# Windowed attention of an encoder layer on eight cores: heads one after the other, or two side by side in halves of TensorE's array

**Profiler page.** One profiled execution on the slowest core, in us unless ns is written; L12 is line 12 of the kernel. 1 busy time (PEld: TensorE's weight loads), 2 busy tenths in 40 slices (PEclk: granted clock), 3 DMA queues, 4 the chain that ended last, 5 costly groups with the idle time before them and its releaser, 6 DMA issues.

```text
span 801.0 us, 9882 instructions; the slowest of 8 cores (787.1 to 801.0 us)
## 1 busy us (share of the span) xinstructions
PE 708.2 (88%) x3866; PEld 597.6 (75%) x3866; DVE 383.5 (48%) x610; ACT 347.6 (43%) x609; POOL 379.0 (47%) x173
## 2 busy tenths in 40 slices
PE   0449979788999999999999999799999999999970
PEld 0246867676977899776676777599999999877750
DVE  2838999884110910003477522856566566200061
ACT  1545867674325353116355423255555555422200
POOL 1537788774532454321000034057777777755510
PEclk9959998897999999996599999899999999999995
DMA  7470110041352222312343150244444444443201
GB/s 177 163 210 1 70 71 1 0 139 37 111 172 80 79 79 81 110 46 83 106 142 95 31 176 27 80 144 135 143 141 136 145 142 132 148 132 126 85 10 61
DMA packets 25153, 81.01 MB, mean 101 GB/s; under 512 B 3440, under 2 KB 4080, under 8 KB 25106
## 3 DMA queue, kind: packets, MB, share of 16 engines
q1 hardware_dynamic: 25106, 80.37, 31.8%
HBM read 76.14 MB, written 2.81 MB: 99 GB/s over the span
## 4 chain that ended last, share of the span: by engine, by line
PE 74%; DVE 9%; SPq 5%; ACT 3%; issue 3%; DMA 2%; POOLq 0%; POOL 0%; DVEq 0%; ACTq 0%
PE ps L104 19%; PE ps L106 19%; PE ps L105 19%; PE ps L1429 4%; PE ps L1455 4%; PE ps L1442 2%; SPq L395 2%; DMA conv<-in_conv 2%; DVE kx_area L899 2%; DVE stats L853 1%; PE ps L1236 1%; PE ps L1237 1%; PE ps L1476 1%; DVE mid L943 1%; PE ps L1415 1%
## 5 line engine op out<-in xcount | busy, mean ns | idle before, releaser
L380 POOL TENSOR_TENSOR w_split<-w_raw,w_split 128x1024 fp32r<-128x1024 f32 x94 | 226.6, 2415 | 194.0 <-ACT w_split L373 194.0
L373 ACT ACTIVATE w_split<-w_raw 128x1024 fp32r<-128x1024 f32 x94 | 99.2, 1055 | 116.8 <-PE ps L106 103.2
L104 PE MATMUL ps<-mid_r,w_split 128*128 128x344 f32 x352 | 113.1, 321 | 2.8 <-DVE mid_r L1171 2.8
L105 PE MATMUL ps<-mid_r,w_split 128*128 128x344 f32 x352 | 112.7, 320 | 0.0
L106 PE MATMUL ps<-mid_r,w_split 128*128 128x344 f32 x352 | 112.6, 320 | 0.0
L104 PE MATMUL ps<-w_split,big_r 128*128 128x512 f32 (+2 forms) x260 | 103.6, 399 | 2.0 <-POOL w_split L380 1.6
L106 PE MATMUL ps<-w_split,big_r 128*128 128x512 f32 (+2 forms) x260 | 102.4, 394 | 0.0
L105 PE MATMUL ps<-w_split,big_r 128*128 128x512 f32 (+2 forms) x260 | 102.2, 393 | 0.0
L104 PEld LDWEIGHTS ps<-mid_r,w_split 128*128 128x128 f32 x352 | 66.6, 189 | 3.1 <-DVE mid_r L1171 3.1
L105 PEld LDWEIGHTS ps<-mid_r,w_split 128*128 128x128 f32 x352 | 66.5, 189 | 0.0
L106 PEld LDWEIGHTS ps<-mid_r,w_split 128*128 128x128 f32 x352 | 66.5, 189 | 0.0
(11 more groups left out here) (196 smaller groups left out, 1414.8 us busy)
## 6 DMA issues: line engine op xcount, KB each, us to landing
w_raw<-in_w_units SPq DMA_DIRECT2D x100, 512.0 KB, 3.4
big<-in_bias SPq DMA_DIRECT2D x24, 304.0 KB, 2.9
big<-in_x_remote SPq DMA_DIRECT2D x9, 456.0 KB
w_split_x<-in_x_window SPq DMA_DIRECT2D x6, 512.0 KB, 14.7
vg_area<-in_x_remote SPq DMA_DIRECT2D x6, 456.0 KB
qk_area<-vg_area SPq DMA_DIRECT2D x4, 344.0 KB, 5.2
gains<-in_ln_g SPq DMA_DIRECT2D x2, 512.0 KB, 5.0
gains<-in_ln_b SPq DMA_DIRECT2D x2, 512.0 KB, 5.8
```

The costliest lines, as they stand in the source:

```text
L104: pe.matmul(out, lh, rh, start=first, stop=False)
L105: pe.matmul(out, lh, rl, start=False, stop=False)
L373: act.activation(w_of(n)[0], raw[:, n % RAW, :], ACT.Copy).then_inc(w_hi, 1)
L380: pool.tensor_tensor(lo, raw[:, n % RAW, :], hi.bitcast(F32), ALU.subtract).then_inc(w_lo, 1)
```

**Starting point.**

| what | value |
|---|---|
| device time, median of 3 runs | 797.72 us (795.01 to 801.2) |
| the profiled execution's own span (slowest core, core 7) | 801.0 us |
| spans of the other seven cores | 787.1 to 797.2 us |
| PE (TensorE) busy over the span | 708.2 us, 88% |
| DVE (VectorE) / ACT (ScalarE) / POOL busy | 383.5 / 347.6 / 379.0 us |
| chain of work that ended last, share of TensorE | 74% |
| attention on core 7, first scores to last weighing | 371.8 to 457.9 us |
| granted TensorE clock, 370 to 395 us / 400 to 490 us | 0.50 / 1.00 of 2.4 GHz |

**Task.**

```python
def neighbourhood_attention(q, k, v, rpb):          # 8 heads of 64, a window of 8 x 16 positions
    ...
    s = jnp.einsum('bhrnqd,bhrnkcd->bhrnqkc', qh, kg).astype(jnp.float32) * (NA_DH ** -0.5)
    s = s + bias.astype(jnp.float32)[None]
    s = jnp.where(col_in[None, None, None, :, :, None, :], s, -jnp.inf)
    p = jax.nn.softmax(s, axis=(-2, -1))
    o = jnp.einsum('bhrnqkc,bhrnkcd->bhrnqd', p.astype(v.dtype), vg)
    ...

proj = x @ w_in[l]
o_gla = gla_mixer(gq, gk, gv, gg, glr, ...)         # its chunk states run in a chain: s = d_c * s + u_c
o_na = neighbourhood_attention(nq, nk, nv, na_rpb[l])
mix = jnp.concatenate([o_gla, o_na], axis=-1) @ w_out[l]
```

**Modification.** Two heads of a tile make a pair (NP = 12). Scores of the pair are issued in turn on the two row halves, into four banks; weighing alternates between the two column halves, into one bank. The buffers of turned probabilities go from two to four, the bias tiles from three to four. The maximum is taken as a minimum of the negated sum, and exp has scale -1, so that the step that negated the maximum goes away. Each engine's loop goes by pairs; the chain steps are four a pair for ten pairs.

```diff
-BIASES, PROBS = 3, 4
+NP = NJ // 2
+BIASES, PROBS = 4, 4
...
-            per = -(-2 * GLA_H * (NCH - 1) // (NJ - 4))
+            per = -(-2 * GLA_H * (NCH - 1) // (NP - 2))
...
 # ScalarE
-                act.wait_ge(maxed, n + 1)
+                act.wait_ge(biased, n + 1)
                 p_of = s[0:rows, i, 0:KEYS_OF[t]]
-                act.activation(p_of, p_of, ACT.Exp, bias=nmax[0:rows, i:i + 1],
+                act.activation(p_of, p_of, ACT.Exp, bias=nmax[0:rows, i:i + 1], scale=-1.0,
...
-            for n in range(NJ + 4):
-                if n >= 4 and n % 2:
-                    attended_hi(n - 4)
-                if n < NJ:
-                    exponentials(n)
-                if 2 <= n < NJ + 2:
-                    copy_probs(n - 2)
+            for m in range(NP + 2):
+                for n in (2 * m, 2 * m + 1):
+                    if n < NJ:
+                        exponentials(n)
+                for n in (2 * m - 2, 2 * m - 1):
+                    if 0 <= n < NJ:
+                        copy_probs(n)
+                if m >= 2:
+                    attended_hi(m - 2)
...
 # VectorE
-                dve.tensor_tensor_reduce(s[0:rows, i, 0:keys], src, bias[0:rows, n % BIASES, 0:keys], 1.0, LOWEST,
-                                         ALU.add, ALU.max, smax[0:rows, i:i + 1]).then_inc(biased, 1)
+                dve.tensor_tensor_reduce(s[0:rows, i, 0:keys], src, bias[0:rows, n % BIASES, 0:keys], -1.0, -LOWEST,
+                                         ALU.add, ALU.min, nmax[0:rows, i:i + 1]).then_inc(biased, 1)
...
-            for n in range(NJ + 4):
-                if n < NJ:
-                    add_bias(n)
-                if 1 <= n <= NJ:
-                    invert_sum(n - 1)
-                if n < NJ:
-                    negate(n)
-                if 1 <= n <= NJ:
-                    scale(n - 1)
-                if 2 <= n < NJ + 2:
-                    copy_probs(n - 2)
-                if n >= 4 and n % 2:
-                    attended_lo(n - 4)
-                for k in chain_at(n):
+            for m in range(NP + 2):
+                if m < NP:
+                    add_bias(2 * m)
+                    add_bias(2 * m + 1)
+                if 1 <= m <= NP:
+                    copy_probs(m - 1)
+                if m >= NP:
+                    mask(m - NP)
+                steps = chain_at(m)
+                for k in steps[0:2]:
                     chain(k)
-                if n >= NJ + 1 and n < NJ + 3:
-                    mask(n - NJ - 1)
+                if m < NP:
+                    invert_sum(2 * m)
+                    scale(2 * m)
+                for k in steps[2:]:
+                    chain(k)
+                if m >= 2:
+                    attended_lo(m - 2)
+                if m < NP:
+                    invert_sum(2 * m + 1)
+                    scale(2 * m + 1)
...
 # TensorE
+            def scores(m):
...
+                need(pe, biased, 2 * m)
                 for i in range(2):
                     j0, j1 = i * HALF, min((i + 1) * HALF, KEYS_OF[t])
-                    mm = pe.matmul(ps[0:rows, b + i, 0:j1 - j0], lhs, nk[side, h // 2, t * P + j0:t * P + j1], start=True, stop=True)
-                mm.then_inc(s_done, 1)
+                    for side in range(2):
+                        mm = pe.matmul(ps[0:rows, 2 * side + i, 0:j1 - j0], nq[half_of(side), h // 2, own_cols(t)],
+                                       nk[half_of(side), h // 2, t * P + j0:t * P + j1], start=True, stop=True)
+                        if i == 1:
+                            mm.then_inc(s_done[side], 1)
...
-                need(pe, pt_act, n)
-                need(pe, pt_dve, n)
+                need(pe, pt_act, n - 1)
+                if n % 2 == 0:
+                    need(pe, pt_dve, n // 2)
                 for k in range(KT):
                     keys = key_rows(t, k)
+                    bank, at = (4 + n % 2, k * P) if k < 4 else (6, n % 2 * P)
...
+            def weigh(m):
...
+                pe.wait_ge(pt_act, 2 * m + 2)
+                pe.wait_ge(pt_dve, m + 1)
+                need(pe, na_lo, m)
                 for k in range(KT):
                     keys = key_rows(t, k)
-                    mm = pe.matmul(ps[half_of(h % 2), 6 + n // 2 % 2, 0:rows], nv[0:keys, t + k, h * DH:(h + 1) * DH],
-                                   pt[0:keys, n % 2, k, 0:rows], start=k == 0, stop=k == KT - 1)
-                mm.then_inc(pv_done, 1)
+                    for side in range(2):
+                        cols = slice((h + side) * DH, (h + side + 1) * DH)
+                        mm = pe.matmul(ps[half_of(side), 7, 0:rows], nv[0:keys, t + k, cols],
+                                       pt[0:keys, 2 * (m % 2) + side, k, 0:rows], start=k == 0, stop=k == KT - 1)
+                        if k == KT - 1:
+                            mm.then_inc(pv_done[side], 1)
...
             scores(0)
-            scores(1)
-            for n in range(NJ + 2):
...
+            for m in range(NP + 1):
+                if m + 1 < NP:
+                    scores(m + 1)
+                elif m < NP:
+                    pe.wait_ge(biased, NJ)
+                    chunk_scores(0)
+                    chunk_scores(1)
+                if m < NP:
+                    turn_probs(2 * m)
+                    turn_probs(2 * m + 1)
+                if m >= 1:
+                    weigh(m - 1)
```

More of the change, by code:

```diff
@@ L153, in encoder @@
         eps, rms_eps = sb("eps", [P, 1]), sb("rms_eps", [P, 1])
-        smax, nmax, psum_p, pinv = (sb(name, [P, PROBS]) for name in ("smax", "nmax", "psum_p", "pinv"))
+        nmax, psum_p, pinv = (sb(name, [P, PROBS]) for name in ("nmax", "psum_p", "pinv"))
         ss, rms_inv = sb("ss", [P, NTILE, GLA_H]), sb("rms_inv", [P, NTILE, GLA_H])
@@ L211, in encoder @@
         at += PROBS * KEYS
-        pt = cut(big, at, 2, KT, P)
-        at += 2 * KT * P
+        pt = cut(big, at, 4, KT, P)
+        at += 4 * KT * P
         state = cut(big, at, GLA_H, NCH, DV)
@@ L258, in encoder @@
         bias_in = [sem(f"bias_in_{i}") for i in range(BIASES)]
[L259 to L262, removed]
+        s_done = [sem(f"s_done_{side}") for side in range(2)]
+        biased, p_done, inverted, scaled = (sem(n) for n in ("biased", "p_done", "inverted", "scaled"))
+        pv_done = [sem(f"pv_done_{side}") for side in range(2)]
+        t_done, pt_act, pt_dve, na_hi, na_lo = (sem(n) for n in ("t_done", "pt_act", "pt_dve", "na_hi", "na_lo"))
         a_zeroed, a_done, a_masked, o_done = (sem(n) for n in ("a_zeroed", "a_done", "a_masked", "o_done"))
@@ L368, in split_hi @@
             if U_OUT + SLOTS <= n < U_UP:
-                act.wait_ge(pv_done, NJ)
+                for side in range(2):
+                    act.wait_ge(pv_done[side], NP)
             else:
@@ L762, in copy_probs, with attended_hi @@
                 act.wait_ge(t_done, n + 1)
-                need(act, pv_done, n - 1)
+                for side in range(2):
+                    need(act, pv_done[side], n // 2 - 1)
                 rows = TILE[t]
-                act.activation(pt[:, n % 2, 0:4, 0:rows], ps[:, 4, :].rearrange("p (k q) -> p k q", k=4)[:, :, 0:rows],
+                act.activation(pt[:, n % 4, 0:4, 0:rows],
+                               ps[:, 4 + n % 2, :].rearrange("p (k q) -> p k q", k=4)[:, :, 0:rows],
                                ACT.Copy).then_inc(pt_act, 1)
[L768 to L772, removed]
-            for n in range(NJ + 4):
-                if n >= 4 and n % 2:
-                    attended_hi(n - 4)
-                if n < NJ:
-                    exponentials(n)
-                if 2 <= n < NJ + 2:
-                    copy_probs(n - 2)
+            def attended_hi(m):
+                t, h = JOBS[2 * m]
+                for side in range(2):
+                    act.wait_ge(pv_done[side], m + 1)
+                act.activation(mix[:, 0, 4 + h // 2, own_cols(t)], ps[:, 7, 0:TILE[t]], ACT.Copy).then_inc(na_hi, 1)
+            for m in range(NP + 2):
[7 more added lines that the diff above has]
+                    attended_hi(m - 2)
             for n in range(U_OUT + SLOTS, U_UP):
@@ L1013, in add_bias @@
                 rows, i, keys = TILE[t], n % PROBS, KEYS_OF[t]
-                dve.wait_ge(s_done, n + 1)
+                dve.wait_ge(s_done[n % 2], n // 2 + 1)
                 dve.wait_ge(bias_in[n % BIASES], 16 * (n // BIASES + 1))
@@ L1026, in invert_sum @@
                 dve.reciprocal(pinv[0:rows, i:i + 1], psum_p[0:rows, i:i + 1]).then_inc(inverted, 1)
[L1028 to L1032, removed]
             def scale(n):
@@ L1039, in scale, with copy_probs, attended_lo @@
                 dve.tensor_scalar(p_of, p_of, pinv[0:rows, i:i + 1], None, ALU.mult).then_inc(scaled, 1)
-            def copy_probs(n):
-                t, _ = JOBS[n]
+            def copy_probs(m):
+                t, _ = JOBS[2 * m]
                 rows, keys = TILE[t], key_rows(t, KT - 1)
```

(55 more changed lines are left out.)

**Predicted.** TensorE was taken to bind attention before, VectorE after while chain steps last. Savings per pair summed to about 15 us at best; some 6 us kept back for clock left 9 us saved: predicted 789 us, range 775 to 806.

**Outcome.** Faster: a run takes 2.8% less time than it did.

| | before | after |
|---|---|---|
| device time, median | 799.46 us (4 runs, 795.01 to 805.15) | 777.95 us (4 runs, 777.0 to 778.76) |
| ratio of the times | | 0.9716, interval 0.9672 to 0.976 |
| span of the profiled execution | 801.0 us | 777.0 us |
| spans of all cores | 787.1 to 801.0 us | 768.9 to 777.0 us |
| PE / DVE / ACT / POOL busy, slowest core | 708.2 / 383.5 / 347.6 / 379.0 us | 673.5 / 383.5 / 342.9 / 378.1 us |

The kernel is 21.5 us faster, and the time came from attention: what lies behind it takes about as long as before. On six cores the stage shrank from 80.2 to 81.4 us down to 60.3 to 61.5 us. Cores 4 and 7, the slowest of before, had taken 82.9 and 85.9 us, since the clock stood at its lower level for 24 and 31 us there, against 7 to 14 us on the others; they gained 22.8 and 24.7 us.

What follows compares the result with a forecast made beforehand.

Steps and rivals of the forecast that it cites:

- TensorE binds attention before: Attention before the change: TensorE sets the pace, 3.18 us a head with no gap, 6.36 us a pair at full clock.
- Two heads overlap in the array: Scores on row halves, weighing on column halves: TensorE's pair 3.87 us with perfect overlap, about 4.5 us taken.
- the doubt: Weighing in attention: its ten short weight loads will hardly overlap fully, so about 4.5 us a pair, not 3.87.
- VectorE's pair: Attention after the change: VectorE needs 5.2 us a pair, 5.6 with waits between engines, saving about 0.8 us each over ten pairs.
- the two pairs without chain steps: Attention's two pairs in which VectorE has no chain steps: they save more, about 1.5 us each.
- two or three pairs at the low clock: Attention's pairs at the lower clock level, bound by TensorE: they save some 2 us each.
- Some 6 us kept back for gaps that cost clock: Allowance taken off the saving of about 15 us at best, for TensorE gaps that cost clock, leaving 9 us.
- The fear: TensorE idle a fifth of each pair in attention might drop the clock to its lower level, about 7.3 us a pair.
- The slower kernel of 812 us: Attention staying at low clock: twelve pairs 88 us, outputs behind lose 5 us; slower by over 1% had chance 0.19.
- the forecast of 9 us: Whole kernel: 9 us saved, predicted 789 us; faster by over 1% had chance 0.47.

**Why the prediction had the side right and the size less than half.**

The main cause of the measured 21.5 us is the overlap of two heads in the two halves of TensorE's array. In the new kernel with TensorE's order alone put back to one head at a time the kernel took 800.26 us, ratio 0.9991 (0.9967 to 1.0016) to the kernel before. New loops of the other engines, more buffers and the dropped negate gave nothing without it; what the overlap would give inside the old loops was not tried. With it a pair of heads costs TensorE 3.96 us instead of 6.36, VectorE becomes the pace at 4.76 us, and attention takes 61.2 instead of 81.2 us on a typical core. Of these 20.0 us some 1.5 are lost ahead of the first scores, which now wait for the banks of two heads, and 0.8 behind attention; the other 3.8 of the 21.5 us are a matter of the slowest core, told last below.

Point by point:

- TensorE binds attention before, 3.18 us a head, 6.36 a pair: right. Leaving out VectorE's negate alone, in the kernel before, gave a ratio of 0.9974 (0.9944 to 1.0004).
- Two heads overlap in the array, 3.87 us a pair if perfectly, but 4.5 taken because the short weight loads of weighing would not overlap: the overlap was right, the doubt was not. Two heads' 20 weighing records took 1.24 us, exactly what one head's 10 took. This error changed nothing in the sum, as VectorE was held to bind anyway, and it did.
- VectorE's pair, 5.2 us of work plus 0.4 us of waits: this is the step that failed, a term mis-sized by 0.84 us a pair. It measured 4.76 us. Adding mean durations counts the ends twice (a 0.78 us bias step costs 0.71, a 0.54 us scaling 0.45, and so on down the pair). And there were no waits: the exps and copies on ScalarE ran while VectorE did the chain steps that stand between the bias steps and the scalings, which is just what the order of its loop puts there. So a pair of full 128-row heads saves 1.60 us where 0.8 was forecast, twice as much. In the three pairs behind those, where the tiles get shorter, it is 1.1 to 1.5 us.
- About 1.5 us for each of the two pairs without chain steps and 2 us for each of two or three pairs at the low clock: of the right order, though the latter stand in the sum twice, once among the ten with chain steps. The two pairs ahead of the last went from 5.4 to 4.0 us each, the last from 2.6 to 1.9. Up to the last weighing of the first pair, which holds the stretch at the low clock, 4.4 us were saved on a typical core.
- Some 6 us kept back for gaps that cost clock: too much, and the second step that failed. TensorE was busy 3.20 of each 4.00 us and the granted clock stayed at 1.00 on seven of eight cores once it had risen. On one, core 0, it stood at 0.95 from 410 to 415 us and 0.71 from 415 to 420 us, and its attention took 61.5 us instead of 61.2. The fear was not empty: with the negate put back the pair took 5.26 us, TensorE was idle for longer in it, and on seven of eight cores the clock fell once more for 3.4 us; there too attention grew by no more than 0.5 us from it.
- The slower kernel of 812 us: nothing came of it. Nor does it follow from its own terms: twelve pairs of 7.3 us are 88 us, 2 more than the 86.1 us that attention took on that core before, and with 5 us behind it the sum is about 805 us.
- Put at nothing: the start of attention. The new kernel's first scores wait 1.40 us for ScalarE, since they need the banks of both heads, and begin 1.5 us later after the start of the GLA block ahead than on a typical core before.
- Not foreseen: what the slowest core gained. On the two slowest cores of before the clock had fallen about 4 us ahead of the first scores and stayed down for 24 and 31 us; they lost 1.6 and 4.7 us more in attention than the others. In the new kernel it was down for 7 to 10 us on all eight cores. This was no single case: in 16 undisturbed executions of the kernel before in a later job, the slowest core lay at the median 8.1 us above the median core of its execution, and in the four of the new kernel 3.2 us. In the run with the negate put back the clock fell as early on two cores; it was up again after 14 us on both, and their attention took no longer than that of the others. That the new schedule brings the clock up sooner fits this, but was not tested.

The work behind attention took 343.3 us before and 344.1 after on a typical core. From the start of the GLA block to the last weighing, a typical core saved 18.5 us (86.3 to 67.8) and the slowest 25.2 us (93.0 to 67.8). The 21.5 us of the whole kernel lie between the two. So the forecast of 9 us fell short by its VectorE term and its allowance for the clock, and part of the rest, some 4 us, came from a spread between cores that the prediction did not look at.

That VectorE binds now is shown by adding to it: a 128 x 1 step of 0.15 us put back twice a pair stretched the pair from 4.76 to 5.26 us and attention by 5 us. The same step taken away from the kernel before had been worth nothing.

**What to carry to other kernels.**

In these runs matmuls that use one half of the array overlapped with those of the other half when they stood next to each other with nothing of the full array between them; look for helpers that alternate halves but put full-array work in between. When such a change moves the pace to another engine, add that engine's start-to-start times along its program order, not its mean durations, since the two differed by about a tenth here. After the move, small steps on the new slowest engine are worth their time again, even those that gave nothing before. A time that is set by the slowest of eight cores can hide a change of the typical one: with TensorE's old order in the new loops the median core was 3.7 us slower than before, and the slowest was not.

**What the runs showed of the hardware that was not expected.**

- A later matmul can start ahead of earlier ones that wait for the other half. With all scores of head one ahead of those of head two in program order, the first matmuls of both started 13 ns apart, and the pair took 1.26 us in either order. For weighing, ten short records a head, the second head joined only 0.71 us into the first; in that order the group took 1.95 us, against 1.24 us when the heads alternate, and 2.48 us if nothing had overlapped. The Trainium skill (TensorE: Matmul & The Clock Gate, Architectural detail: the array is 16× 32×32, not 1× 128×128) says that TensorE's queue can pull weight loads ahead of matmuls in flight; here whole matmuls of the other half went ahead too. Turning an inner loop round is therefore no way to switch the overlap off; a full-array transposition between them was.
- Column halves that weigh into the same PSUM bank, each into its own 64 partitions, overlapped fully (20 records of 128 columns in 1.24 us).
- A dependent 0.15 us step on VectorE behind the bias step cost 0.25 us of the engine.
